# A hybrid decoder trunk on eight cores: staging of folded weights, order of the prefix and order of the folds

**Profiler page.** How to read it: one execution, slowest core, us unless ns; L and a number is a source line. 1 busy time by engine, 2 the same in 40 slices (tenths; PEclk the granted TensorE clock), 3 DMA queues, 4 the chain that set the end, 5 groups by cost and what they waited for, 6 DMA issues and landing times.

```text
span 1095.8 us, 17497 instructions; the slowest of 8 cores (1089.1 to 1095.8 us)
## 1 busy us (share of the span) xinstructions
PE 968.1 (88%) x4872; PEld 458.8 (42%) x4872; DVE 441.0 (40%) x716; ACT 387.6 (35%) x743; POOL 420.9 (38%) x433
## 2 busy tenths in 40 slices
PE   1768989649978898679999999999999999999996
PEld 0224554324444444334444444444444444444443
DVE  2288423813844837653453413322222222222345
ACT  2266533534445444454565311211111111111343
POOL 3666036227456375222112565433222333322210
PEclk9889999889999999789999999999999999999998
DMA  8999540281040022202400771003600400000114
GB/s 151 286 200 199 95 78 1 87 186 45 39 117 1 1 78 77 39 1 78 77 1 1 122 125 24 1 1 55 100 1 1 77 1 1 1 1 2 77 78 154
DMA packets 16598, 72.94 MB, mean 67 GB/s; under 512 B 2560, under 2 KB 4736, under 8 KB 12032
## 3 DMA queue, kind: packets, MB, share of 16 engines
q0 software_dynamic: 4896, 32.70, 18.3%
q1 hardware_dynamic: 11616, 39.13, 10.9%
HBM read 89.85 MB, written 14.68 MB: 95 GB/s over the span
## 4 chain that ended last, share of the span: by engine, by line
PE 69%; DVE 10%; issue 6%; DMA 6%; ACT 4%; POOL 2%; DVEq 0%; SPq 0%; ACTq 0%; POOLq 0%
PE psum L349 28%; PE psum L703 19%; PE psum L639 4%; PE psum L657 3%; PE psum L344 3%; DVE sb_scr L1148 3%; PE psum L564 3%; PE psum L486 2%; DMA sb_xt<-x 2%; DMA sb_xt<-xp 2%; PE psum L758 2%; PE psum L363 2%; DMA vo_spill<-sb_xt 1%; DVE sb_scr L1307 1%; PE psum L438 1%
## 5 line engine op out<-in xcount | busy, mean ns | idle before, releaser
L349 PE MATMUL psum<-sb_scr,sb_wreg 128*128 128x512 bf16 x1312 | 304.9, 386 | 18.4 <-DVE sb_scr L1148 10.5
L1296 DVE TENSOR_TENSOR sb_xt<-sb_xt,psum 128x512 f32<-128x512 f32 x184 | 124.0, 684 | 328.8 <-PE psum L703 284.3
L1751 POOL TENSOR_TENSOR sb_scr<-sb_scr 128x512 bf16<-128x512 f32 x128 | 132.3, 1040 | 243.3 <-ACT sb_scr L1102 243.3
L1579 POOL TENSOR_TENSOR sb_scr<-sb_xt 128x512 bf16<-128x512 f32 (+1 forms) x132 | 142.2, 1095 | 212.9 <-PE psum L344 155.1
L349 PEld LDWEIGHTS psum<-sb_scr,sb_wreg 128*128 128x128 bf16 x1312 | 128.3, 99 | 177.9 <-issue 32.3
L1102 ACT ACTIVATE sb_scr<-psum 128x512 f32<-128x512 f32 x128 | 76.4, 597 | 348.3 <-PE psum L349 328.6
L703 PE MATMUL psum<-sb_scr,sb_wreg 128*128 128x512 bf16 x736 | 162.6, 379 | 0.2
L1148 DVE SCALAR_TENSOR_TENSOR sb_scr<-sb_xt,sb_gains,psum 128x512 bf16<-128x512 f32 x128 | 86.9, 741 | 76.4 <-ACT psum L797 76.4
L703 PEld LDWEIGHTS psum<-sb_scr,sb_wreg 128*128 128x128 bf16 x736 | 72.0, 98 | 87.2 <-issue 1.6
L344 PE MATMUL psum<-sb_scr,sb_ones 128*128 128x512 bf16 (+1 forms) x160 | 58.3, 400 | 41.0 <-POOL sb_scr L1579 30.2
L639 PE MATMUL psum<-sb_wreg,sb_scr 128*128 128x512 bf16 x256 | 63.8, 407 | 6.5 <-DVE sb_scr L1148 6.3
(11 more groups left out here) (145 smaller groups left out, 1046.2 us busy)
## 6 DMA issues: line engine op xcount, KB each, us to landing
sb_wreg<-w_ff POOLq DMA_DIRECT2D x12, 1024.0 KB, 12.9
sb_xt<-xp SPq DMA_DIRECT2D x16, 512.0 KB, 16.3
sb_xt<-x SPq DMA_DIRECT2D x16, 512.0 KB, 13.9
y<-sb_xt SPq DMA_DIRECT2D x16, 512.0 KB, 3.0
sb_wreg<-w_in POOLq DMA_DIRECT2D x5, 1024.0 KB, 19.4
sb_scr<-w_ff POOLq DMA_DIRECT2D x4, 1024.0 KB, 16.3
sb_wreg<-w_xk POOLq DMA_DIRECT2D x2, 1024.0 KB, 17.7
sb_scr<-w_xv POOLq DMA_DIRECT2D x2, 1024.0 KB, 17.5
```

Of the source, the lines that this page charges most:

```text
L349: ins = pe.matmul(bank[b], w[:, kc, c0:c0 + 128], src[:, kc, :], start=(kc == 0), stop=(kc == 7))
L1296: v.tensor_tensor(x[:, dc, :], x[:, dc, :], bank[b], ALU.add).then_inc(s_res, 1)
L1579: p.tensor_tensor(sq_at(n, kc)[:, 0:w], src[:, kc, :], src[:, kc, :], ALU.mult).then_inc(s_sq, 1)
L1751: p.tensor_tensor(uT[c % 2][:, fc, :], r, r, ALU.mult).then_inc(s_u, 1)
```

**Old kernel.**

| | before |
|---|---|
| time, median of 3 runs | 1096.11 us (1095.03 to 1098.82) |
| profiled execution, its own time | 1097.29 us |
| profiled execution, span of the slowest core | 1095.8 us |
| spans of the 8 cores | 1089.1 to 1095.8 us |
| mean granted TensorE clock of the cores | 0.953 to 0.964 |
| TensorE busy | 968.1 us (88%) |
| VectorE, ScalarE, GpSimd busy | 441.0, 387.6, 420.9 us |
| chain that ended last | PE 69%, DVE 10%, issue 6%, DMA 6%, ACT 4%, POOL 2% |

**Computes.**

```python
h = rmsnorm(x, norm_mix_g)
q, f_pre, v, g, p = split(h @ w_in)            # 4 x 512 wide, and p of 512
f = lb + (1 - lb) * sigmoid(f_pre)             # k = 1 - f
# gated linear recurrence, 4 heads of 128: S = diag(f) S + k v^T ; o = S^T silu(q)
o_a = rms(o) * hgrn_norm_g * silu(g)
o_b = multiscale_pool(p, w_pool) * pool_scale  # trailing means over 2, 4, 8, 16 tokens
x = x + concat(o_a, o_b) @ w_out
hq, hm = rmsnorm(x, norm_x_g), rmsnorm(mem, norm_mem_g)
# cross-attention, 4 heads of 256, over 256 memory tokens
x = x + softmax((hq @ w_xq) @ (hm @ w_xk)^T / 16) @ (hm @ w_xv) @ w_xo
x = x + square(relu(rmsnorm(x, norm_ffn_g) @ w_ff1)) @ w_ff2
y = rmsnorm(x, final_norm_g)
```

**Modification.** The prefix gets a second buffer for tanh(f) (`thp`), a second PSUM bank for norm sums (6 beside 7), and its first f projections go chunk by chunk after the norm's chunks (`f_chunks`); V of a tile is projected after f of the next one for tile 0. The squares of P0 are shared between ScalarE and VectorE, those of P1 between ScalarE and GpSimd. The first f and v weights are loaded in halves, and the loads of token tiles 1 and 2 wait for a half. The first own tile (`body(0)`) runs f, v, q, g and p and then the folds, with its decay chain ahead of the folds' copies. VO is folded before A, and both go through the two small buffers, 512 KB at a time, to device memory. The load of w_out is issued in the second tile's GpSimd turn, after the first two squares and ahead of the pooling groups, and its fold comes after two g heads instead of ahead of the q heads. The diff, cut to its core:

```diff
+        thp = [th, view(48, 8192, F32, "p (h t) -> p h t", h=4)]
...
-        Ast = [xview(4 + 4 * i, 4096, BF16, "p (d c) -> p d c", d=2) for i in range(2)]
-        VO0 = x0_flat
+        stage = [xview(4 + 4 * i, 4096, BF16, "p (d c) -> p d c", d=2) for i in range(2)]
+        Lb0 = view(44, 4096, F32, "p (h t) -> p h t", h=2)
...
+            return 6 if n in ("P1", "P3", "m0", "Z1") else 7
...
+            two = {"P0": None, "P1": None, "P2": "P0", "P3": "P1", "M": "P2", "m0": "P3", "m1": "M", "Z1": None, "Z2": "Z0"}
+            return two[n] if n in two else NORMS[NI[n] - 1]
...
+            def f_chunks(T):
+
+                w = in_w(IN_F)
+                bb = [take(("f", T, h), "P", (s_th, 4 * T + h + 1)) for h in range(2)]
+                for kc in range(8):
+                    need_hT(f"P{T}", kc)
+                    for h in range(2):
+                        ins = pe.matmul(bank[bb[h]], w[:, kc, 128 * h:128 * h + 128], hT[T % 2][:, kc, :], start=(kc == 0),
+                                        stop=(kc == 7))
+                        if kc == 7:
+                            ins.then_inc(full[bb[h]], 1)
+                f_proj(T, 2, "P")
+                f_proj(T, 3, "P")
...
             pe.wait_ge(s_set, 1)
             for kc in range(8):
                 sums("P0", kc)
+            f_chunks(0)
+            for kc in range(8):
+                sums("P1", kc)
+            f_chunks(1)
+            for n in range(4):
+                v_proj(0, n, "P")
...
+            for T in range(1, 4):
+                if T == 2:
+                    f_chunks(2)
+                    for kc in range(4):
+                        sums("P3", kc)
+                elif T == 3:
+                    need_hT("P3")
+                    for h in range(4):
+                        f_proj(3, h, "P")
+                        sums("M", 2 * h)
+                        sums("M", 2 * h + 1)
...
             def fold_attention():
                 pe.wait_ge(s_kva, 4)
                 pe.wait_ge(s_kvd, 4)
+                for half in range(2):
+                    pe.wait_ge(kv_in["xo"][half], 16)
+                for i in range(8):
+                    h, mc = divmod(i, 2)
+                    for half in range(2):
+                        b = take(("VO", i, half), "P", ((s_kvd if half else s_kva), 4 + i + 1))
+                        for e in range(2):
+                            ins = pe.matmul(bank[b], vT[:, 2 * h + e, 128 * mc:128 * mc + 128], xo_w[half][:, 2 * h + e, :],
+                                            start=(e == 0), stop=(e == 1))
+                        ins.then_inc(full[b], 1)
                 for dc in range(8):
                     if dc % 4 == 0:
                         pe.wait_ge(kv_in["xq"][dc // 4], 16)
                     for hp in range(2):
-                        b = take(("A", dc, hp), "P", ((s_kvd if hp else s_kva), 4 + dc + 1))
+                        b = take(("A", dc, hp), "P", ((s_kvd if hp else s_kva), 12 + dc + 1))
                         for hh in range(2):
                             for e in range(2):
                                 j = 4 * hp + 2 * hh + e
                                 ins = pe.matmul(bank[b][:, 256 * hh:256 * hh + 256],
                                                 xq_w[dc // 4][:, j, 128 * (dc % 4):128 * (dc % 4) + 128], kT[:, j, :],
                                                 start=(e == 0), stop=(e == 1))
...
+                if i == 0:
+                    for h in range(4):
+                        f_proj(4, h, "P")
+                    for n in range(4):
+                        v_proj(4, n, "P")
+                    for h in range(4):
+                        head("q", h)
+                        sums("m1", 2 * h)
+                        sums("m1", 2 * h + 1)
+                    for h in range(4):
+                        head("g", h)
+                    p_proj(1)
+                    fold_attention()
+                    return
...
+                if i == 1:
+                    fold()
+                chain(m, 1)
...
+            def copy_stage():
+
+                for i in range(16):
+                    if i >= 4:
+                        a.wait_ge(st_out[i // 2 % 2], 16 * (i // 4))
+                    b = wait_full(("VO", i, 0) if i < 8 else ("A", i - 8, 0))
+                    a.activation(out=stage[i // 2 % 2][:, i % 2, 0:512], in_=bank[b], func=AF.Copy,
+                                 scale=1.0 if i < 8 else 1.0 / 16).then_inc(s_kva, 1)
...
             copy_p(0, range(4))
-            for i in range(4):
+
+            for h in range(4):
+                tanh_f(4, h)
+            ln_f(4, 0)
+            copy_v(4, 0)
+            exps(0, 0)
+            ln_f(4, 1)
+            copy_v(4, 2)
+            exps(0, 1)
+            rs("m1")
+            for h in range(4):
+                silu_q(0, h)
+            for h in range(4):
+                silu_g(0, h)
+            copy_p(1, range(4))
+            copy_stage()
...
+            scans_prefix(0, 0)
+            scans_prefix(0, 1)
+            norm_prefix(1)
+            kd_prefix(0, 0)
+            kd_prefix(0, 1)
+            copy_v(0, 1)
+            copy_v(0, 3)
+
+            for T in (1, 2):
+                scans_prefix(T, 0)
+                norm_prefix(T + 1, range(4))
                 copy_v(T, 1)
                 copy_v(T, 3)
-                for p in range(2):
-                    if 2 * T + p > 0:
-                        if T:
-                            wait_full(("kdT", T - 1, p))
-                    v.wait_ge(s_ed, 2 * T + p + 1)
-                    for h in (2 * p, 2 * p + 1):
-                        ins = v.scalar_tensor_tensor(kdp[p][:, h % 2, :], th[:, h, :], -1.0, Dp[h], ALU.add, ALU.mult)
-                    ins.then_inc(s_ke, 1)
+                norm_prefix(T + 1, range(4, 8))
+                scans_prefix(T, 1)
+                steps(T - 1)
+                kd_prefix(T, 0)
+                kd_prefix(T, 1)
...
+            scan(0, 0)
+            scan(0, 1)
+            extract(0, 0)
+            sub(0, 0)
+            copy_v(4, 1)
+            mult_ke(0, 0)
+            mult_kx(0, 0)
+            scan(0, 2)
+            scan(0, 3)
+            copy_v(4, 3)
+            extract(0, 1)
+            sub(0, 1)
+            mult_ke(0, 1)
+            mult_kx(0, 1)
+            wait_full(("halo",))
+            norm("m1", xt[:, MSLOT[1]], hT[1])
+            for h in range(4):
+                mult_qe(0, h)
+            copy_stage()
...
+            p.wait_ge(x_in[0][0], 16)
+            load_half(IN_F, 0)
+            load_half(IN_F, 1)
+            p.wait_ge(x_in[1][1], 16)
+            load_half(IN_V, 0)
+            load_half(IN_V, 1)
...
                 next_squares((0, 1))
-                windows(i, (0, 1))
-                next_squares(range(2, 8))
+                if i == 1:
+                    wait_full(("VO", 7, 1))
+                    for half in range(2):
+                        p.dma_start(out=wreg[:, OUT0 + half], in_=w_out_d[half]).then_inc(wo_in[half], 16)
+                windows(i, (0,))
+                next_squares((2, 3))
+                windows(i, (1,))
+                next_squares(range(4, 8))
                 windows(i, (2, 3))
                 kd_of(i, 0)
                 decayed_q(i, 0)
-                if i == 0:
-                    wait_full(("VO", 1, 7))
-                    for half in range(2):
-                        p.dma_start(out=wreg[:, OUT0 + half], in_=w_out_d[half]).then_inc(wo_in[half], 16)
...
-            s.wait_ge(w_in[IN_F], 16)
+            s.wait_ge(w_half[IN_F][0], 16)
             load_x(xp_d, 1, 1)
+            s.wait_ge(w_half[IN_V][0], 16)
             load_x(xp_d, 2, 2)
...
-            for i in range(4):
+            for i in range(8):
                 s.wait_ge(s_kva, 4 + 2 * i + 2)
                 s.wait_ge(s_kvd, 4 + 2 * i + 2)
-                s.dma_start(out=a_d[:, 2048 * i:2048 * i + 2048], in_=Ast[i % 2].rearrange("p d c -> p (d c)")).then_inc(a_out[i % 2], 16)
+                dst = vo_d if i < 4 else a_d
+                s.dma_start(out=dst[:, 2048 * (i % 4):2048 * (i % 4) + 2048],
+                            in_=stage[i % 2].rearrange("p d c -> p (d c)")).then_inc(st_out[i % 2], 16)
             s.dma_start(out=wst.rearrange("p g c -> p (g c)"), in_=w_pool_d).then_inc(wp_in, 16)
-            s.wait_ge(s_kva, 20)
-            s.wait_ge(s_kvd, 20)
-            s.dma_start(out=vo_d, in_=VO0).then_inc(vo_out, 16)
-            s.wait_ge(vo_out, 16)
             load_x(x_d, 2, MSLOT[2])
```

More of the change, by code:

```diff
@@ L179, in gcol, with th_of, lb_of @@
             return gains[:, c:c + 1]
+        def th_of(T):
+            return thp[T % 2] if T < 4 else th
+        def lb_of(i, p):
+            return Lb0 if i == 0 and p else Lb
         def spread(ap, n, w):
@@ L199, in build_program @@
         w_in = [sem(f"w_in{i}") for i in range(5)]
+        w_half = {u: [sem(f"w_in{u}_{i}") for i in range(2)] for u in (IN_F, IN_V)}
```

(133 more changed lines are left out.)

269 lines of the change are left out of this document (91 added, 178 removed).

**Effect.** New time over old: 0.9918, so faster.

| | before | after |
|---|---|---|
| time, median | 1097.14 us (6 runs) | 1087.47 us (6 runs) |
| ratio of after to before | | 0.9918 (0.9905 to 0.9931) |
| span of the slowest core, profiled | 1095.8 us | 1085.5 us |
| TensorE busy | 968.1 us (88%) | 975.6 us (90%) |

The change wins 0.82%, 9 us. Forecast were 1067 us, 29 us less than before, with 1053 to 1081 as the range. One of the six runs of each kernel was a slow one (1249.35 us before; 1103.78 us after, with a lower granted clock on four of the cores): it is in the medians, and not in the ratio.

A forecast was written before the change was run, and what follows sets the result against it. TensorE was taken to bound the kernel, busy 968 of 1096 us, with only gaps before 580 us to win. 1096 - 17 (folds) - 12 (prefix) = 1067 us, 8 in 10 between 1053 and 1081.

The forecast's parts named there:

- The folds and the gap behind them: about 17 us: 195 to 260 us: staging VO in small buffers takes the 15.82 us store off the chain; of 24.6 us idle some 8 stay.
- a few us against the later fold of w_pool into w_out: Behind g heads: the fold's later w_out load may still cost a few us, which is inside the range.
- The decay work is now done before the folds, so that both copy engines serve the folds alone: 195 to 220 us: the first tile's decay work, with VectorE 21.48 of 25 us busy, leaves the folds; no separate size.
- The prefix: about 12 us: Prefix: about 6 us from half-loads of the first f weights, 6 us from two th buffers and two norm banks.
- the 6 us foreseen: Start of prefix: with halved weight loads and an earlier second token tile, f and tile 1 begin about 6 us earlier.
- VectorE's work stays, so I take half: 45 to 76 us: of 12.2 us TensorE idle, 6 us won, as VectorE's work stays and the DMA engines are saturated.
- DMA saturated, tiles and weights come late: Up to about 120 us: late token tiles, V and xk lose 12 us in the prefix; 1102 us in all; slower 0.03.
- The stall at the w_out fold: Behind tile 2's squares: the w_out load stalls its fold, losing 18 us there, part of the slower case.

**Why the prediction was wrong: the gap was won, the work moved ahead of it was not charged, and the prefix's lead was lost before its end.**

The main cause of the measured outcome: the change wins 21 us from the folds on, and loses 11.5 us in the heads of the first own tile just ahead of them, while the prefix, which was to win 12 us, wins nothing. The heads are TensorE's work from the first own tile's p projection to the second's: its f, v, q and g projections. Medians over the cores put the folds at 18.6 instead of 25.7 us, the stretch behind them up to the third tile's p projection at 46.1 instead of 60.1 us, the heads at 51.0 instead of 39.5 us, and the end of the prefix with the memory projections at 146.1 us in both kernels. One more us goes between the heads and the folds. The third tile's p projection so starts 8.0 us earlier (270.9 instead of 278.9 us), and the time fell by 9 us.

**"The folds and the gap behind them: about 17 us."** Right in direction, 21 us in size, but with only one of two paths named. The prediction took the 15.8 us store and the load of the token tile behind it for the chain on which TensorE waits, and allowed a few us against the later fold of w_pool into w_out. Before the change TensorE waited 12.8 us for w_out's load, and then 1.7 us for the token tile's squares, which ended last, at 260.3 us. So the store's chain did bound the stretch, and w_out's load bounded it almost as late; to win the 14 us behind the folds both had to go. With the fold alone put back in its old place the kernel took 1104.4 us, 15 us more, and TensorE waited 15.3 us for w_out: the later place hides that load behind four q and two g heads, and in the changed kernel it is worth not a few us but the whole gain of the stretch (61.6 us without it, 60.1 before the change). What the small stores are worth with w_out loaded as early as before, and what the later fold is worth with the large store, was not tried. The load of w_out was issued 18 us later in that kernel than before the change, but took 16.3 instead of 24.5 us, so the large store beside it may have slowed it; no run shows that.

**"The decay work is now done before the folds, so that both copy engines serve the folds alone."** True, and the folds ran faster for it. The step that failed is that nothing was charged where that work went. VectorE and ScalarE now do it beside the heads, and ScalarE's silu of the q heads stands behind it; with the pooling groups joined TensorE waits 2.4 us for that silu before it can use a PSUM bank again, and 2.5 us for squares. With the chain put back among the copies (pooling groups joined in both kernels) the heads took 40.1 instead of 46.4 us and the folds 32.9 instead of 19.4, and the kernel took 0.47% more. The move is a good one with the two small buffers, with a price of 6.3 us that the sum left out. Against the kernel before, whose folds had the chain among their copies and one large buffer, the folds won only 7.1 us.

**The order on GpSimd.** The prediction did not speak of the new order of squares and pooling groups and gave it no term. In the first own tile the second group no longer fills the time until the first norm sum of the next tile frees a square's buffer; GpSimd idles 14.05 us and then does the group while TensorE waits 9.2 us in all for squares. With the two groups joined in that tile alone the kernel took 1082.2 us, 0.40% less than the changed one, and the heads 46.4 instead of 51.0 us. So nearly all of the 11.5 us has been found: 4.6 by the split groups, 6.3 by the decay chain. That v now comes ahead of q is not to blame: with v behind g the kernel was slower, 1090.2 us.

**"The prefix: about 12 us."** The first f head did start 6.7 us earlier (20.0 instead of 26.7 us, medians over the cores), close to the 6 us foreseen, and on the slowest cores TensorE idled 4.8 instead of 12.2 us from 45 to 76 us. What failed is the step from there to the end: a lead at the front was counted as won. By the medians the lead was 13 us behind the second f projection, 12 us behind the third, 5 us behind the fourth, and 1 us at the start of the K projection. That last loss is the memory tokens' norm, which VectorE now does behind the last scans, copies and state steps: it let TensorE wait 5.0 us and start the K projection at half the clock. With that norm moved ahead of the scans the p projection behind the memory work started at 140.5 instead of 146.1 us, and the median core's span fell from 1081.1 to 1076.1 us; the kernel's time was 1085.5 us, a gain inside its noise, because the slowest cores lost time again at the folds' stores. The 7 us lost between the third and the fourth f projection are not settled. In the slowest core VectorE waited 5.2 us for ScalarE's ln of f (77 to 82 us), after ScalarE had waited 7.1 us for VectorE's state step, and the same pair of waits came again at 92 to 110 us (8.2 and 5.2 us); no run took them away.

**"VectorE's work stays, so I take half."** From 76 to 106 us VectorE was busy 18.3 of 30 us after the change, against 25.6 before, so there it wasn't its amount of work that held the prefix. That it was the order in which ScalarE and VectorE wait for each other is read from the waits just named, and not shown by a run.

**"DMA saturated, tiles and weights come late"**, the way to 1102 us, did not come about: of TensorE's own waits in the prefix behind the first norm only one is for a weight, 4.6 us for w_in at the first f head. The stall at the w_out fold that it also named came to 1.0 us.

With both orders mended (groups joined, memory norm early) the kernel took 1078.2 us, a ratio of 0.9838 to before: inside the forecast range, and still 11 us above the forecast.

**What to carry to other kernels.**

When a change fills a gap with work from elsewhere, price the place that the work moves to: here the chain put beside the heads saved 13.5 us and cost 6.3. When two waits stand one behind the other, look where the second would end without the first: here 12.8 us of waiting for a weight hid a tile that came almost as late, and the gain needed both gone. When a helper engine's in-order program alternates between two consumers, check which of its items waits for a buffer, and put the independent item ahead of that wait, not behind it. And time won at the front of a pipeline counts only if the last join (here the norm of the memory tokens) comes forward with it.

**What the runs showed of the hardware.**

Scans on VectorE and elementwise work on GpSimd slowed each other. In VectorE's timeline of the changed kernel (core 7) the same pair of scans, with two inputs in SBUF each, took:

```profile
164.92 2.34 DVE L1392 TENSOR_TENSOR_SCAN sb_scr<-sb_smask,sb_scr 128x512 f32<-128x512 bf16 x2 [19.34 <-ACT sb_scr L859]
...
172.86 3.99 DVE L1392 TENSOR_TENSOR_SCAN sb_scr<-sb_smask,sb_scr 128x512 f32<-128x512 bf16 x2
```

The first pair ran while GpSimd stood still, the second beside the squares and adds shown above, whose two adds took 3.91 us where they took 2.27 us before the change. With the groups joined, when the same two adds ran ahead of the scans, they took 2.27 us again. So the pooling group that TensorE waited for became dearer by running beside the chain. The chain itself did not lose by its move: before the change its second pair of scans ran beside GpSimd's work as well and took 4.30 us. The Trainium skill, page "SBUF — State Buffer", section "Who interferes with whom", states that a VectorE instruction with two SBUF inputs contends with a GpSimd instruction that reads SBUF. By that rule the two should slow each other, and the trace agrees: 2.34 against 3.99 us for the scans, 2.27 against 3.91 us for the adds.

A wait is paid twice where it lowers the clock. Behind the 5.0 us in which TensorE stood still the granted clock was 0.61 in the mean over 7.2 us, and 16 matmuls of the K projection took 3.57 us at the lower level (1.2 GHz) where they took 1.91 us at 2.4 GHz. With the memory norm early the wait was gone and the clock in a like stretch was 1.00.

Stores of one size, 512 KB, in one execution took 2.6 us on one core and 6.1 us on another; with two staging buffers the folds of the second core took 4.4 us more. The cores' spans spread over 12.6 us in that run, against 5.9 us in the changed kernel. Whether the other cores' traffic does this was not tested.
